# Hybrid decoder step on eight cores: the entry of the chunked scan, with a split sample convolution, projection blocks in front of the scan, and no barrier

## The edit

The convolution of the sample rows (`sconv_dve`, `sconv_act`) runs in two parts. Part 0, tiles 8 to 23, which hold B and C, goes ahead of VectorE's work on job 42; part 1, tiles 0 to 7, goes behind the taps of job 43. The turning of B and C goes right behind the matmuls of job 43. Five blocks of z follow it on TensorE, a sixth stands between the steps of round -1, and rounds 5, 6 and 7 have four blocks in place of six: none behind the decays of head groups 2 and 3. ScalarE copies three of the first blocks out ahead of the last SiLU of the convolution, and applies SiLU to z tiles 0 and 1 in round -1; later tiles follow as their blocks are copied. In rounds 5 to 7 ScalarE takes its fourth copy ahead of the cast of the state to bfloat16 (part 4), where in the earlier rounds the last copy stands behind it (part 5). The barrier is gone; single waits stand in its place, and two scratch tiles move by 128 elements.

```diff
--- before.py
+++ after.py
@@ -56,7 +56,7 @@
     blocks, of_job, before_in_bank, holder = [], [], {}, {}
     slot, before_in_slot, user = [], [], {}
     for j, (kind, i, col, spans) in enumerate(jobs):
-        if kind in "Z" and i == 0 or kind == "C" and i == 0:
+        if kind == "C" and i == 0:
             holder = {}
         slot.append(j % 8 if kind in "PX" else j % 4)
         before_in_slot.append(user.get(slot[j]))
@@ -137,7 +137,6 @@
         d_wout = [sig("d_wout%d" % b) for b in range(2)]
         d_res = [sig("d_res%d" % b) for b in range(9)]
         d_y = sig("d_y")
-        bar = sig("bar")
 
         act_init, dve_init = sig("act_init"), sig("dve_init")
         act_hn, dve_hn, pe_tr = sig("act_hn"), sig("dve_hn"), sig("pe_tr")
@@ -266,11 +265,6 @@
         def cwsc(i, f):
             return cvec[:, 136 + 16 * i + f:137 + 16 * i + f]
 
-        def barrier(e, k, who):
-
-            e.drain().then_inc(*bar(k, who))
-            e.wait_ge(bar.handle, 4 * (k + 1))
-
 
         HN = [([(0, 128, xs[128 * i:128 * (i + 1), :])], 128, 128 * i) for i in range(8)]
         HN += [([(0, 16, xsm), (16, 16, xs[1024:1040, :])], 32, 0)]
@@ -470,7 +464,13 @@
             ins.then_inc(*pe_mm(n))
             yield
 
+
+        Z_FIRST = 5
+        Z_PARTS = {(-1, 0): 1}
+        Z_PARTS.update({(i, part): 1 for i in range(8) for part in range(6) if i < 5 or part in (0, 1, 2, 4)})
+
         def z_steps_pe(e):
+            e.wait_ge(*act_smp.at("spread", 1))
             for n in range(OF_JOB[JZ][0], OF_JOB[JS][0]):
                 for _ in proj_steps_pe(e, n):
                     yield
@@ -529,26 +529,32 @@
                                        op0=ALU.mult, op1=ALU.add).then_inc(*dve_conv("tap", j, i))
 
 
-        sct = [gi[:, 4096 + 768 * b:4864 + 768 * b].bitcast(F32).rearrange("p (a b) -> p a b", a=24) for b in range(2)]
-
-        def sconv_dve(e):
-            def wide(v):
-                return v.unsqueeze(2).to_broadcast([128, 24, 16])
-
-            e.wait_ge(*act_ev.at(OF_JOB[JZ - 1][2]))
+        sct = [gi[:, 4224 + 768 * b:4992 + 768 * b].bitcast(F32).rearrange("p (a b) -> p a b", a=24) for b in range(2)]
+
+        SPARTS = [(8, 24), (0, 8)]
+
+        def sconv_dve(e, part):
+            a, b = SPARTS[part]
+            s0, s1 = sct[0][:, a:b, :], sct[1][:, a:b, :]
+
+            def wide(c):
+                return cvec[:, c + a:c + b].unsqueeze(2).to_broadcast([128, b - a, 16])
+
+            e.wait_ge(*act_ev.at(OF_JOB[JZ - 1 if part else JZ - 9][2]))
             e.wait_ge(*act_buf.at(len(BUFS) - 1))
-            e.tensor_copy(out=sxraw[:], in_=sraw[:, :, :, 3]).then_inc(*dve_conv("rows"))
-            e.tensor_tensor(out=sct[0], in0=sraw[:, :, :, 0], in1=wide(cvec[:, 0:24]), op=ALU.mult).then_inc(*dve_conv("stap", 0))
+            e.tensor_copy(out=sxraw[:, a:b, :], in_=sraw[:, a:b, :, 3]).then_inc(*dve_conv("rows", part))
+            e.tensor_tensor(out=s0, in0=sraw[:, a:b, :, 0], in1=wide(0), op=ALU.mult).then_inc(*dve_conv("stap", part, 0))
             for i in range(1, 4):
-                e.tensor_tensor(out=sct[1], in0=sraw[:, :, :, i], in1=wide(cvec[:, 24 * i:24 * i + 24]), op=ALU.mult).then_inc(*dve_conv("sprod", i))
-                e.wait_ge(*dve_conv.at("sprod", i))
-                e.tensor_tensor(out=sct[0], in0=sct[0], in1=sct[1], op=ALU.add).then_inc(*dve_conv("stap", i))
-                e.wait_ge(*dve_conv.at("stap", i))
-            e.tensor_tensor(out=sct[0], in0=sct[0], in1=wide(cvec[:, 96:120]), op=ALU.add).then_inc(*dve_conv("sbias"))
-
-        def sconv_act(e):
-            e.wait_ge(*dve_conv.at("sbias"))
-            e.activation(out=sxp, in_=sct[0], func=AF.Silu).then_inc(*act_conv("ssilu"))
+                e.tensor_tensor(out=s1, in0=sraw[:, a:b, :, i], in1=wide(24 * i), op=ALU.mult).then_inc(*dve_conv("sprod", part, i))
+                e.wait_ge(*dve_conv.at("sprod", part, i))
+                e.tensor_tensor(out=s0, in0=s0, in1=s1, op=ALU.add).then_inc(*dve_conv("stap", part, i))
+                e.wait_ge(*dve_conv.at("stap", part, i))
+            e.tensor_tensor(out=s0, in0=s0, in1=wide(96), op=ALU.add).then_inc(*dve_conv("sbias", part))
+
+        def sconv_act(e, part):
+            a, b = SPARTS[part]
+            e.wait_ge(*dve_conv.at("sbias", part))
+            e.activation(out=sxp[:, a:b, :], in_=sct[0][:, a:b, :], func=AF.Silu).then_inc(*act_conv("ssilu", part))
 
 
         def decay_pe(e):
@@ -724,6 +730,8 @@
             c0, L = chunk(i)[0:2]
             with_y = i >= 0
             if i < 0:
+                e.wait_ge(*act_conv.at("silu", JZ - 1))
+                e.wait_ge(*act_smp.at("bc", 1))
                 ssd_xtok_pe(e, i)
             else:
                 e.wait_ge(*dve_ssd.at("add", i - 1, 0))
@@ -735,22 +743,22 @@
             for g in range(4):
                 ins = e.transpose(out=btok_ps[0:L, g, :], in_=post[16 + g][:, c0:c0 + L], identity=identb[:])
             ins.then_inc(*pe_ssd("btok", i))
-            yield 4
+            yield 0
             if with_y:
                 ssd_seg_pe(e, i, 0)
                 ssd_abc_pe(e, i, 0)
-                yield 4
+                yield 1
                 ssd_seg_pe(e, i, 1)
                 ssd_abc_pe(e, i, 1)
-                yield 4
+                yield 2
                 ssd_y_pe(e, i, 0)
                 ssd_seg_pe(e, i, 2)
                 ssd_abc_pe(e, i, 2)
-                yield 4
+                yield 3
                 ssd_y_pe(e, i, 1)
                 ssd_seg_pe(e, i, 3)
                 ssd_abc_pe(e, i, 3)
-                yield 4
+                yield 5
                 ssd_y_pe(e, i, 2)
                 ssd_y_pe(e, i, 3)
             e.wait_ge(*act_ssd.at("btok", i))
@@ -913,20 +921,22 @@
                 e.copy(out=(decx if q == 0 else dtx), in_=bank(7)[:, 256 * q:256 * q + 256].rearrange("p (j b) -> p j b", j=16)).then_inc(*act_smp("spread", q))
 
         def bc_pe(e):
+            e.wait_ge(*act_conv.at("ssilu", 0))
             for q in range(8):
                 ins = e.transpose(out=bank(4 + q // 4)[0:16, 128 * (q % 4):128 * (q % 4 + 1)], in_=sxp[:, 16 + q, :], identity=identf)
                 if q % 4 == 3:
                     ins.then_inc(*pe_smp("bc", q // 4))
-            e.wait_ge(*act_smp.at("bc", 1))
 
         def bc_act(e):
             for q in range(2):
                 e.wait_ge(*pe_smp.at("bc", q))
+                if q == 0:
+                    e.wait_ge(*pe_mm.at(OF_JOB[JZ - 5][2]))
                 e.copy(out=bctok[0:16, 512 * q:512 * (q + 1)], in_=bank(4 + q)[0:16, :]).then_inc(*act_smp("bc", q))
 
         def smp_prep_dve(e):
             e.wait_ge(*act_smp.at("spread", 1))
-            e.wait_ge(*act_conv.at("ssilu"))
+            e.wait_ge(*act_conv.at("ssilu", 1))
             e.tensor_tensor(out=xdts, in0=sxp[:, 0:16, :], in1=dtx, op=ALU.mult).then_inc(*dve_smp("xdt"))
             e.memset(ysT.rearrange("p a b -> p (a b)"), 0.0).then_inc(*dve_smp("clear"))
 
@@ -993,6 +1003,8 @@
             e.wait_ge(*act_ev.at(OF_JOB[JZ + i][2]))
             if i == 14:
                 e.wait_ge(*d_scr.at())
+            if i < 2:
+                e.wait_ge(*dve_conv.at("tap", JZ - 1, 2))
             e.activation(out=zt[i], in_=zraw[i % 2][:, OWN0:NE], func=AF.Silu).then_inc(*act_z("silu", i))
             e.activation(out=szs[:, i, :], in_=zraw[i % 2][:, 0:16], func=AF.Silu).then_inc(*act_z("sample", i))
 
@@ -1381,13 +1393,15 @@
                     buffers_pe(e, j - 33)
                 if j >= 41 and j < 43:
                     spread_pe(e, j - 41)
-            barrier(e, 0, "pe")
+                if j == 43:
+                    bc_pe(e)
             gate = z_steps_pe(e)
-            bc_pe(e)
+            for _ in range(4 * Z_FIRST):
+                next(gate)
             for i in range(-1, 8):
-                for room in ssd_pe(e, i):
-                    for _ in range(room if i >= 0 else 0):
-                        next(gate, None)
+                for part in ssd_pe(e, i):
+                    for _ in range(4 * Z_PARTS.get((i, part), 0)):
+                        next(gate)
             fin_pe(e)
             for j in range(JS, JS + 64):
                 for b, n in enumerate(OF_JOB[j]):
@@ -1427,6 +1441,8 @@
                     buffers_act(e, j - 34)
                 if 42 <= j < 44:
                     spread_act(e, j - 42)
+                if j == 43:
+                    sconv_act(e, 0)
                 if j < 2:
                     conv_evict_act(e, j, OF_JOB[j][0])
                     if j == 0:
@@ -1449,19 +1465,29 @@
                 if j == 29:
                     e.wait_ge(*dve_dt.at("dta", "O", 1))
                     e.activation(out=dtS[:, 1, :], in_=dtS[:, 1, :], func=AF.Exp).then_inc(*act_smp("da"))
+            gate = iter(range(OF_JOB[JZ][0], OF_JOB[JS][0]))
+            copied, gated = 0, 0
+            for _ in range(Z_FIRST - 2):
+                z_copy_act(e, next(gate))
+                copied += 1
```

(29 more changed lines are left out.)

## The computation

```python
z_ssd, xbc, dt_raw, z_sc, b_sc, c_sc, h_sc = jnp.split(hn @ w_in, SPLITS, axis=-1)
xbc_full = jnp.concatenate([ssd_buf, xbc], axis=1)
xbc_c = jax.nn.silu(causal_dwconv(xbc_full, conv_ssd_w) + conv_ssd_b)   # 24 column tiles of 128: 16 x, 4 B, 4 C
y, new_state = ssd_chunked(...)        # prompt: 8 chunks of 128 tokens, and the 16 meta tokens ahead of them
y, new_state = ssd_recurrent(...)      # sample: one token
y = y + d_skip[:, None] * xs
y = y.reshape(b, t, D_SSD) * jax.nn.silu(z_ssd)          # z: 16 column tiles
y_ssd = rmsnorm(y, ssd_norm_w)
v = c_sc * h_sc
y_sc = rmsnorm(b_sc * causal_dwconv(v, conv_sc_w) * jax.nn.silu(z_sc), sc_norm_w)
out = jnp.concatenate([y_ssd, y_sc], axis=-1) @ w_out
```

## Baseline

| | us |
|---|---|
| time, median of 3 runs | 1563.11 (1562.43 to 1563.56) |
| the profiled execution, its own time | 1556.92 |
| its span on the slowest core (core 3) | 1555.4 |
| spans of the eight cores | 1537.5 to 1555.4 |
| PE, DVE, ACT busy in the span | 1374.8 (88%), 827.9 (53%), 660.4 (42%) |
| chain that ended last, PE's share | 67% |
| mean granted TensorE clock of the core | 0.948 |

### Profiler output for the unedited kernel

One profiled execution on the slowest core, in us unless ns is written; L12 is line 12 of the kernel. 1 busy time (PEld: TensorE's weight loads), 2 busy tenths in 40 slices (PEclk: granted clock), 3 DMA queues, 4 the chain that ended last, 5 costly groups with the idle time before them and its releaser, 6 DMA issues.

```text
span 1555.4 us, 26590 instructions; the slowest of 8 cores (1537.5 to 1555.4 us)
## 1 busy us (share of the span) xinstructions
PE 1374.8 (88%) x9462; PEld 830.7 (53%) x9462; DVE 827.9 (53%) x1791; ACT 660.4 (42%) x1336; POOL 103.5 (7%) x146
## 2 busy tenths in 40 slices
PE   1888877999995788888899989999599999899997
PEld 1454444666663555555565656666366654344443
DVE  4545556556545555565536797665365538111117
ACT  4566455457542666667445534444234220000005
POOL 0100000000001211111000000000000000000000
PEclk9879999999996989999999999999799999999999
DMA  9844444344331112122566889989789729353335
GB/s 264 163 90 89 93 95 60 55 68 69 55 53 21 28 29 42 28 31 33 99 122 122 145 157 193 179 171 174 174 164 193 142 61 225 70 88 69 54 54 220
DMA packets 71301, 165.06 MB, mean 106 GB/s; under 512 B 3930, under 2 KB 39130, under 8 KB 65668
## 3 DMA queue, kind: packets, MB, share of 16 engines
q0 software_dynamic: 19152, 81.93, 35.3%
q1 hardware_dynamic: 51648, 81.05, 18.6%
q10 hardware_dynamic: 372, 0.38, 0.1%
HBM read 218.48 MB, written 27.32 MB: 158 GB/s over the span
## 4 chain that ended last, share of the span: by engine, by line
PE 67%; DMA 9%; DVE 9%; ACT 8%; issue 6%; SPq 0%; ACTq 0%; DVEq 0%
PE ps L467 45%; PE ps L1278 12%; DMA ssm_smp<-s_post 3%; DMA s_post<-xs 2%; ACT s_gi L781 2%; DVE s_big L528 2%; DMA s_Sf<-xs 1%; DMA s_post<-sssm 1%; DMA s_big<-xs 1%; PE ps L342 1%; PE ps L672 1%; DVE s_post L1036 1%; PE ps L765 1%; PE ps L686 1%; PE ps L719 1%
## 5 line engine op out<-in xcount | busy, mean ns | idle before, releaser
L467 PE MATMUL ps<-s_big,s_Wp 128*128 128x352 bf16 x4992 | 783.4, 317 | 7.4 <-DVE s_tsb L1138 4.1
L467 PEld LDWEIGHTS ps<-s_big,s_Wp 128*128 128x128 bf16 x4992 | 492.1, 99 | 273.2 <-issue 10.9
L528 DVE SCALAR_TENSOR_TENSOR s_big<-s_big,s_cvec 128x1040 f32<-128x1040 f32 (+1 forms) x132 | 173.2, 1312 | 51.7 <-ACT s_big L502 42.5
L467 PE MATMUL ps<-s_post,s_Wp 128*128 128x512 bf16 x640 | 150.3, 396 | 2.6 <-DVE s_ss L316 2.6
L446 POOL DMA_DIRECT2D s_Wp<-w_cols x124 | 65.9, 533 | 1093.2 <-PE ps L467 1014.2
L976 DVE SCALAR_TENSOR_TENSOR s_post<-s_Sf,s_smp_f,s_post 128x128 f32<-128x128 f32 x256 | 88.9, 347 | 80.9 <-ACT s_post L965 51.0
L1278 PE MATMUL ps<-s_Wp,s_gi 128*128 128x512 bf16 x512 | 112.9, 383 | 7.0 <-DVE s_big L1313 4.9
L1278 PE MATMUL ps<-s_Wp,s_post 128*128 128x512 bf16 x512 | 113.2, 383 | 0.0
L467 PEld LDWEIGHTS ps<-s_post,s_Wp 128*128 128x128 bf16 x640 | 64.2, 102 | 80.3 <-issue 14.3
L494 ACT COPY s_big<-ps 128x352 f32<-128x352 f32 (+1 forms) x88 | 44.3, 515 | 143.4 <-PE ps L467 143.2
L1347 ACT ACTIVATE s_Sb<-s_big 128x2048 bf16<-128x2048 f32 x6 | 11.5, 1911 | 207.2 <-DVE s_big L1313 207.2
(11 more groups left out here) (228 smaller groups left out, 1398.5 us busy)
## 6 DMA issues: line engine op xcount, KB each, us to landing
s_Wp<-w_cols POOLq DMA_DIRECT2D x124, 512.0 KB, 6.4
ssm_smp<-s_post SPq DMA_DIRECT2D x16, 1024.0 KB, 8.5
s_Wp<-w_out POOLq DMA_DIRECT2D x8, 2048.0 KB, 15.8
s_gi<-xs SPq DMA_DIRECT2D x12, 1024.0 KB, 7.7
s_Sf<-scr SPq DMA_DIRECT2D x16, 512.0 KB, 12.3
s_big<-xs SPq DMA_DIRECT2D x6, 1024.0 KB, 23.1
y_own<-s_big SPq DMA_DIRECT2D x6, 1024.0 KB, 3.9
s_Sf<-xs SPq DMA_DIRECT2D x2, 1024.0 KB, 15.1
```

The costliest lines, as they stand in the source:

```text
L467: ins = e.matmul(bank(bk)[:, 0:c1 - c0], lhsT=Wslot[s][:, kt, :], rhs=src[:, kt, c0:c1], start=(kt == 0), stop=(kt == 15))
L528: e.scalar_tensor_tensor(out=acc[rb][:, lo:hi], in0=raw[rb][:, i + lo:i + hi], scalar=cw(i, ct), in1=acc[rb][:, lo:hi], op0=ALU.mult, op1= ...
```

## On the chip

New time over old: 0.993, so faster.

| | before | after |
|---|---|---|
| first comparison, runs | 1562.77 us median (1559.88 to 1563.56, 4 runs) | 1550.33 and 1552.23 us |
| ratio, 95% interval | | 0.993 (0.9906 to 0.9954) |
| second comparison, on one chip with the experiments | 1560.11 us median | 1551.54 us median |
| ratio, 95% interval | | 0.9943 (0.9931 to 0.9956) |
| profiled execution, slowest core's span | 1555.4 us | 1550.7 us |

Executions in which the cores of one die ran slow (two of the changed kernel here, 1672.93 and 1686.34 us) are in no ratio and in no mean of spans, while a median is over all runs. The first ratio rests on two runs and is worth 11 us; the second, on six, 9 us.

The account below looks back on a forecast made before the run. The prediction took the entry to be bound by a chain through the taps, sample convolution and turning of B and C, not by TensorE. Entry 5.4 plus rounds 5 to 7 1.5 gave 6.9 us less: 1556.2 us, range 1551.5 to 1560.5.

Parts of the forecast that it names:

- one term too small: Scan entry, last matmuls of job 43 to round -1: forecast to gain about 5.4 us.
- one with the wrong sign: Last three rounds of the scan, two z blocks fewer each: forecast to gain 1.5 us in all.
- The entry: Before round -1: transposes start 4.7 us earlier and give about 0.7 back at full clock; about 5.4 us gained.
- The mis-sized term: TensorE work before round -1: turning B and C 1.9 us, 1.6 in the sum; transposes at full clock give about 0.7.
- The sixth block of z: In round -1: this block hides behind VectorE's scaling of x.
- the six moved blocks are not worth 15 us: At the scan start: no gain of six blocks' worth, 15 us, since they now stand on TensorE's own path.
- Rounds 5 to 7: Two blocks fewer each: nothing gained behind head group 3, about 0.5 us behind group 2; 1.5 us over three rounds.
- the removed blocks only filled waits: Last three rounds: behind head group 3 TensorE waits 1.65 us for DVE even with the block, so removal gives nothing.
- The cast of the state: Last three rounds: the fourth copy ahead delays it by about 1.3 us, paid for by the SiLU that moved away.
- The strongest way to the other side: Rounds 5 to 7: clock a tenth lower over some 80 us of matmuls, costing 8 us, near 1564; slower 0.05, same 0.12.

## Looking back

### Why the prediction was right about the time, and where its sum was not

The main cause of the gain: the sample convolution and the turning of B and C left the chain between the last matmuls of x, B and C and the first round of the scan. From the last eviction of that projection (ScalarE's last copy of it out of PSUM) to VectorE's first sum of the scan's state it took 25.34 us before and 17.74 after, on all eight cores, 7.6 us less. With this part alone (the convolution split, B and C turned early, no barrier, the blocks of z where they had been) the kernel took 0.9936 of the time before (0.9923 to 0.9949), and the whole change in the same comparison 0.9943 (0.9931 to 0.9956). As a mean over all cores the spans were 9.3 and 7.1 us shorter. That agrees with three parts measured apart: 7.6 us at the entry, some 2 us more where the barrier is taken out, some 2 us less where the z blocks are moved.

- **Direction and size.** Forecast was 1556.2 us, 6.9 us less, within 1551.5 to 1560.5. Measured were ratios of 0.993 (two runs) and 0.9943 (six runs), 11 and 9 us less. On the 1563.11 us of before these ratios give 1552.2 and 1554.2 us, inside the range, the first near its lower end; the two runs behind it took 1550.33 and 1552.23 us. The direction held. The sum had one term too small, one with the wrong sign and none for the barrier, and that it still came within 2 to 4 us is partly luck, since these misses offset each other.
- **The entry, forecast 5.4 us, measured 7.6.** The mechanism was as said: TensorE turns B and C at once, runs five blocks of z, and finds the last SiLU of the convolution ready. The mis-sized term is what TensorE's work costs at either clock. The first transposes of round -1 start 12.64 us behind the eviction where they were 18.43 us behind it: 5.8 us gained where 4.7 were forecast, since the turning took 1.04 us and not the 1.6 to 1.9 allowed for it, and started 0.26 us before that eviction. From there to the first state sum it was 6.91 us and became 5.10: 1.8 us, where 0.7 was allowed. The sixteen transposes alone went from 1.86 to 1.06 us. The profile before had the reason: a granted clock of 0.51 over 20 us in which TensorE was busy for 6.10, near the lower of its two levels; it became 1.00, the higher, with TensorE busy for 17.72. The rule of the Trainium skill, page "TensorE: Matmul & The Clock Gate", section "What's actually happening", is that the throttled state is the default and activity releases it; these two stretches agree with it. The sixth block of z, put between the first transposes and those of the first chunk, hid behind VectorE's scaling of x as forecast.
- **That the six moved blocks are not worth 15 us.** This held, and more strongly than forecast: they are worth nothing, and in sum cost some 2 us (mean span 1543.0 us with them moved, 1540.9 us without). Without blocks ahead of the scan the first state sum came at 17.70 us, with them at 17.74. They put 1.9 us of their own work ahead of the transposes (12.64 against 10.79 us) and gave it back by a clock of 1.00 in place of 0.57.
- **Rounds 5 to 7, forecast 1.5 us shorter: wrong.** As a mean of the cores they took 97.5 and 97.7 us in two executions of the changed kernel and 97.8 with its barrier put back; with six blocks in each of these rounds they took 94.2 us in the kernel before, 97.2 with only two scratch tiles moved, 95.4 without its barrier and 95.7 in the change without moved z blocks. So they did not get shorter; by these means they got about 2 us longer. The step that failed is that it took the matmuls of these rounds at an unchanged clock. That the removed blocks only filled waits was right: the wait for VectorE's sum behind head group 3 grew from 1.65 to 3.12 us. But with more idle time the granted clock was 0.83 where it had been 0.94 on the same core, and work on the path ran at the lower level: in round 6 of that core one block of z took 4.23 us for 2.55 and the last transposes 1.89 us for 1.40. The cast of the state, with a copy now ahead of it, was to be 1.3 us late and paid for by the SiLU that moved away: it was 1.9 us late, and paid for, since ScalarE's first exponentials of rounds 6 and 7 came only 0.2 and 0.5 us later. With the four-block rounds moved to the front, the clock of 0.82 moved there too, and rounds 0 to 2 took 98.0 us in place of 94.6, on every core. What lowers the clock at one block and not at the same block of another kernel stays open.
- **The strongest way to the other side.** It was that emptier rounds are granted a lower clock and lose 8 us, ending near 1564. The clock did fall, by a tenth. It did not cost 8 us, since TensorE had fewer matmuls to run and stood before waits: PE was busy for 71.98 us in these rounds and 79.29 before. In round 6 the clock was at its lower level for 9 us near the end, of which TensorE was busy for 5.88. The net was a loss of about 2 us, which the entry outweighed.
- **The barrier.** The forecast gave it no price. Taken out of the kernel before by itself it left the entry at 25.30 us, so it had not held the chain there. Put back into the changed kernel it cost 1.2 us at the entry, where ScalarE arrives after TensorE. The kernel before without it was still 0.9981 (0.997 to 0.9991) of the time, its mean span 2.1 us shorter, and an edit that only moved two scratch tiles gave 1.0002 (0.9989 to 1.0016). The changed kernel with the barrier back gained 4.2 us of mean span, the changed kernel 7.1 us. So the barrier seems to cost some 2 to 3 us in either kernel, though the second figure compares two chips; where they lie stays open, and the forecast had no term for them.

### What to carry to other kernels

Where one engine's late, small work (here the convolution of a few sample rows) heads a chain that all others wait for, run the part whose inputs are long there ahead of the last big tile: together with the early turning of B and C that gave the whole 7.6 us here, and the kernel with this part and no barrier was at least as fast as with the z blocks moved as well. Filling the wait with matmuls that must be done anyway gains nothing if they are then taken out of places where they filled other waits. Price TensorE's work at the clock the stretch will be granted once the change is in: both misses of the sum, 2.2 us at the entry and some 3.5 us in the last rounds (1.5 us gain forecast, about 2 us lost), were for the most part of this kind.

### What the hardware showed that was not expected

- With two of six blocks of z taken out of a round, the granted clock of the three rounds fell from 0.91 to 0.96 down to 0.81 to 0.84, on every core of every trace, at the front of the scan and at its end, and the rounds took as long or longer: 98.0 us for rounds 0 to 2 with 669 matmuls, 94.6 us with 765.
- Ten microseconds of waiting in front of the scan (TensorE idle for 10.01 us, PEclk 0.57) and the same time filled with 80 matmuls (PEclk 1.00) led to the same first state sum, 17.70 and 17.74 us behind the last eviction.
- One profiled execution does not settle a difference of 3 us in the scan: the eight cores of the kernel before spread from 92.2 to 97.5 us over rounds 5 to 7, while their entries agree to 0.03 us.
